# Other matmuls in TensorE's wait during the expert routing of a two-layer trunk

**Profile.** One profiled execution on the slowest core, in us unless ns is written; L12 is line 12 of the kernel. 1 busy time (PEld: TensorE's weight loads), 2 busy tenths in 40 slices (PEclk: granted clock), 3 DMA queues, 4 the chain that ended last, 5 costly groups with the idle time before them and its releaser, 6 DMA issues.

```text
span 1598.6 us, 23293 instructions
## 1 busy us (share of the span) xinstructions
PE 1552.1 (97%) x8975; PEld 1334.6 (83%) x8975; DVE 1122.5 (70%) x995; ACT 919.0 (57%) x856; POOL 40.9 (3%) x66
## 2 busy tenths in 40 slices
PE   6999999899999999998899999999999999999996
PEld 6889998899988889997688788887887878878784
DVE  5636465544446455565688888888889888888885
ACT  5544433433435545344577676766767677767673
POOL 3000000000001000001000000000000000000000
PEclk9999999999999999999999999999999999999998
DMA  9544444655455544436898999989999899999991
GB/s 310 185 158 134 157 159 145 221 177 183 143 182 175 171 132 158 133 133 198 303 341 281 367 328 337 368 301 364 330 336 367 300 366 327 336 367 328 340 349 55
DMA packets 285550, 401.30 MB, mean 251 GB/s; under 512 B 15144, under 2 KB 218032, under 8 KB 285488
## 3 DMA queue, kind: packets, MB, share of 16 engines
q1 hardware_dynamic: 284208, 398.20, 74.0%
q0 software_dynamic: 1280, 2.24, 0.4%
HBM read 399.29 MB, written 1.05 MB: 250 GB/s over the span
## 4 chain that ended last, share of the span: by engine, by line
PE 91%; DVE 5%; issue 1%; ACT 1%; DMA 1%; POOL 0%; POOLq 0%; SPq 0%; DVEq 0%; ACTq 0%
PE ps L1406 28%; PE ps L1408 27%; PE ps L1407 27%; DVE w_lo L1204 3%; PE ps L1747 2%; PE ps L1740 1%; PE ps L1509 1%; DVE xres L1246 1%; PE ps L1534 1%; PE ps L1510 1%; DMA raw<-in_w_in 1%; PE ps L1520 0%; PE ps L1667 0%; DVE hn L903 0%; PE ps L1760 0%
## 5 line engine op out<-in xcount | busy, mean ns | idle before, releaser
L1204 DVE TENSOR_TENSOR w_lo<-raw,w_hi 128x2048 fp32r<-128x2048 f32 x261 | 596.9, 2292 | 98.8 <-ACT w_hi L770 96.1
L770 ACT CAST w_hi<-raw 128x2048 fp32r<-128x2048 f32 x260 | 497.5, 1913 | 224.3 <-PE ps L1408 224.3
L1406 PE MATMUL ps<-act_hi,w_hi 128*128 128x256 f32 x1120 | 318.8, 285 | 2.8 <-DVE act_lo L911 2.8
L1407 PE MATMUL ps<-act_lo,w_hi 128*128 128x256 f32 x1120 | 316.7, 283 | 0.0
L1408 PE MATMUL ps<-act_hi,w_lo 128*128 128x256 f32 x1120 | 316.7, 283 | 0.0
L1406 PE MATMUL ps<-w_hi,xs_hi 128*128 128x512 f32 x708 | 286.3, 404 | 3.0 <-DVE w_lo L1204 3.0
L920 DVE TENSOR_TENSOR w_lo<-raw,w_hi 128x2048 fp32r<-128x2048 f32 x80 | 182.8, 2290 | 146.1 <-ACT w_hi L580 146.0
L1408 PE MATMUL ps<-w_hi,xs_lo 128*128 128x512 f32 x708 | 279.4, 395 | 0.0
L1407 PE MATMUL ps<-w_lo,xs_hi 128*128 128x512 f32 x708 | 279.2, 394 | 0.0
L580 ACT CAST w_hi<-raw 128x2048 fp32r<-128x2048 f32 x80 | 152.3, 1908 | 166.0 <-PE ps L1408 159.3
L1406 PEld LDWEIGHTS ps<-act_hi,w_hi 128*128 128x128 f32 x1120 | 214.6, 192 | 6.4 <-issue 2.6
(11 more groups left out here) (295 smaller groups left out, 1783.5 us busy)
## 6 DMA issues: line engine op xcount, KB each, us to landing
raw<-in_moe_w SPq DMA_DIRECT2D x348, 512.0 KB, 8.7
raw<-in_moe_w SPq DMA_DIRECT2D x88, 1024.0 KB, 9.7
raw<-in_w_in SPq DMA_DIRECT2D x36, 1024.0 KB, 6.0
raw<-in_w_gate SPq DMA_DIRECT2D x24, 1024.0 KB, 5.1
raw<-in_ffn_w SPq DMA_DIRECT2D x44, 512.0 KB, 4.7
raw<-in_ffn_w SPq DMA_DIRECT2D x11, 1024.0 KB, 5.0
raw<-in_w_o SPq DMA_DIRECT2D x8, 1024.0 KB, 5.1
raw<-in_w_pb SPq DMA_DIRECT2D x4, 1024.0 KB, 5.1
```

Of the source, the lines that this page charges most:

```text
L770: act.copy(w_hi[:, slot, :], src).then_inc(e_hi[t], 1)
L1204: dve.tensor_tensor(w_lo[:, slot, :], raw[:, 3 * t + fs, :] if src is None else src, f32(w_hi[:, slot, :]), ALU.subtract).then_inc(e_lo[t], 1)
L1406: pe.matmul(o, a_hi, b_hi, start=start, stop=False, skip_group_check=True)
L1407: pe.matmul(o, a_hi, b_lo, start=False, stop=False, skip_group_check=True)
```

**Old kernel.**

- time of the kernel, median of 2 runs: 1604.49 us
- span of the profiled execution: 1598.6 us
- TensorE matmuls busy: 1552.1 us (97%), 8975 records
- TensorE weight loads busy: 1334.6 us (83%)
- VectorE busy: 1122.5 us (70%)
- ScalarE busy: 919.0 us (57%)
- chain of waits that ended last, TensorE's share: 91%
- read from HBM: 399.29 MB

**Computes.**

```python
def moe_swiglu(h, w_router, w1, w3, w2):
    logits = (h @ w_router).astype(jnp.float32)
    top_vals, top_idx = lax.top_k(logits, TOP_K)
    top_w = jax.nn.softmax(top_vals, axis=-1)
    gate = jnp.sum(jax.nn.one_hot(top_idx, N_EXPERTS, dtype=jnp.float32) * top_w[..., None], axis=-2)
    gate = gate.astype(h.dtype)
    out = jnp.zeros_like(h)
    for e in range(N_EXPERTS):
        out = out + gate[..., e:e + 1] * swiglu(h, w1[e], w3[e], w2[e])
    return out

def reference(x, ...):
    for l in range(DEPTH):
        h = rms_norm(x, g_mix[l])
        x = x + hybrid_mixer(h, ...)
        h = rms_norm(x, g_ffn[l])
        i = l // 2
        if l % 2 == 0:
            x = x + swiglu(h, ffn_w1[i], ffn_w3[i], ffn_w2[i])
        else:
            x = x + moe_swiglu(h, w_router[i], moe_w1[i], moe_w3[i], moe_w2[i])
    return rms_norm(x, g_final)
```

**Patch.** The first call of `keep_warm`, twelve bf16 matmuls of 384 moving columns, is replaced by 80 float32 matmuls of 80 to 128 columns and 60 fp32r matmuls of 88 to 176 columns. They write the same bank; they read the normalised hidden state `hn` and its split transpose `act_hi`, `act_lo`. The second call, of six, stays.

```diff
+            def fill_f32(width, count):
+
+                for i in range(count):
+                    pe.matmul(ps[:, 3, 0:width], hn[:, i % TT, (i // TT % KD) * P:(i // TT % KD + 1) * P],
+                              hn[:, (i + 1) % TT, 0:width], start=True, stop=True, skip_group_check=True)
+
+            def fill_f32r(width, count):
+
+                for i in range(count):
+                    pe.matmul(ps[:, 3, 0:width], act_hi[:, i % KD, 0:P], act_lo[:, (i + 1) % KD, 0:width],
+                              start=True, stop=True, skip_group_check=True)
+
...
             ins.then_inc(r_logit, 1)
-            keep_warm(12)
+            fill_f32(88, 36)
+            fill_f32(80, 24)
+            fill_f32(96, 12)
+            fill_f32(128, 8)
+            fill_f32r(88, 24)
+            fill_f32r(176, 12)
+            fill_f32r(128, 12)
+            fill_f32r(96, 12)
             pe.wait_ge(r_chosen, 1)
```

**Estimate beforehand.** TensorE was taken to bound the kernel behind the wait: fillers of likeliest 24.5 us less the 2.52 us wait delay it about 22 us, from 1604.49 to 1626.5 us, slower by 1.4%, range 1618 to 1636.

**Outcome.** Run time went up by 1.4%.

The changed kernel takes 1626.54 us (median of 2 runs, 1624.90 and 1628.18) against 1604.49 us: 22.05 us more, a ratio of 1.0144 with a 95% interval of 1.0126 to 1.0162. It is slower, by less than 2%.

The account below looks back on a forecast made before the run.

Parts of the forecast that it names:

- The mechanism that the prediction named: In TensorE's wait for the choice of experts: fillers outlast the wait, so TensorE reaches the ranks about 22 us later.
- its own sum for the fillers: 80 float32 and 60 fp32r fillers in the wait for the experts' choice: together 21 to 26 us, likeliest 24.5.
- The wait as a budget: Between the first old filler (760.67) and the matmul on the chosen experts (763.19), a filler can use 2.52 us.
- The cost of a float32 filler: 80 float32 fillers in the wait: two records each, 160 records at 0.093 to 0.118 us, 15 to 19 us.
- The upper figure: Cost of a float32 record: 0.118 us, from 32 records of 128 columns that take 3.81 us.
- Its reason: Float32 fillers: fewer columns help little because the weights must be loaded; 8-column records still cost 0.093 us each.
- The cost of an fp32r filler: 60 fp32r fillers in the wait: one record each at 0.093 to 0.12 us, 5.6 to 7.2 us, an estimate.
- Its case for the upper end of its range: Fp32r fillers below 256 columns could cost as much as float32 or more, 0.24 us each: about 1636 us.
- Nothing gives it back: Behind the wait, in the expert stage, nothing recovers the delay of about 22 us.
- The support that the prediction gave: Expert stage: TensorE busy 199.79 of 200 us from 900 us on; weight loads wait 228.6 and 132.8 us for splits.
- loads and splits ahead of TensorE had stopped already: Behind the wait: loads and splits that could run ahead had stopped, with a DMA share of 0.07 at 775-780 us.
- The prediction's strongest case against itself: Expert stage limited by transfers, DMA share 1.00, so full buffers absorb the delay: 1605 us; no separate chance given.

**Why the prediction came out as it did.**

The cause of the slowdown is shown: fillers of 24.61 us stand in a wait of 2.52 us, and the 22.09 us that are left delay all the work of the experts, to the end of the kernel; 22.05 us were measured. With only 14 such fillers, which end just inside the wait, the kernel took 1601.28 us, beside 1604.34 for the kernel before; with the 80 float32 ones alone 1619.91 us, 15.48 us over it. The mechanism that the prediction named, fillers longer than the wait whose excess arrives at the end, was right, though not all that it gave in support. That its 1626.5 us met the measured 1626.54 us to its last digit is luck: its own sum for the fillers ran from 21 to 26 us, with the 24.5 picked near the upper end without a division into its terms, and the two timed runs are 3.28 us apart.

- The wait as a budget. The prediction took the 2.52 us of the kernel before, between the first old filler and the matmul on the chosen experts, as all that a filler can use. This held: with fillers that fit, the distance from the logits' transposes to that matmul was 2.74 us, as before the change; with the float32 ones alone the time past the wait (15.45 us) was the time lost (15.48 us).
- The cost of a float32 filler. The prediction took two records for each matmul and, from four records with 8 columns and from a gather with 128, 0.093 to 0.118 us for each record, so 15 to 19 us. Measured were 0.112 us and 17.89 us. The upper figure was a misreading: the 3.81 us of the gather's 32 records include the end of the last one, and from its first start to the next matmul (764.79 to 768.35) it is 0.111 us for each, which would have given 17.8 us. Its reason, that narrow matmuls are held by the load of their weights, was right: with 8 moving columns and 64 instead of 128 stationary ones a record took 0.107 instead of 0.214 us (both at half the clock), and all 140 fillers at their own widths but in bf16 took 6.27 us. The page "TensorE: Matmul & The Clock Gate" of the Trainium skill, section "LDWEIGHTS (loading the stationary operand)", has the load go by its columns at P / 1.2 ns, which gives 107 ns for 128; the trace has 112 ns at the full clock. At half the clock the runs have 214 ns for 128 columns and 107 ns for 64, so here the load goes with the granted clock, and the formula's 107 ns holds only for the upper of its two levels; the measurement decides.
- The cost of an fp32r filler. One record each at 0.093 to 0.12 us, 5.6 to 7.2 us, was called an estimate, since no full-height fp32r matmul under 256 columns was in the profile. Measured were 0.112 us and 6.72 us. Its case for the upper end of its range, that fp32r below 256 columns costs 0.24 us, did not come.
- What the clock did. The prediction had no step for it; its sum tacitly took the full clock for the new fillers. In the changed kernel that held, at 1.00 through all 24.61 us. But it was not safe: with 8 moving columns in place of 80 to 176 the granted clock fell to 0.50 after some 2 us of matmuls without a gap, a record took 0.214 us, and the kernel took 1646.94 us. Had the widths of the change been that small, the same sum would have missed by 20 us.
- Nothing gives it back. This held: the offset between the traces was 24.7 us at the first scatter and 24.5 us at the last matmuls, 2.65 us of which the profiled execution had before the fillers began. The support that the prediction gave was partly wrong. It pointed to TensorE busy 199.79 of 200 us from 900 us on, but right behind the gather TensorE is not always busy: in the window from 775 to 780 us it worked 3.40 of 5.00 us, and from the first matmul of expert 0 to the first scatter it is idle for 2.97 us, waiting for VectorE's low parts of the weights. There a delay could have been absorbed. It was not: after the change the same stretch again has 2.97 us idle, because a cast of weights waits until TensorE has released the slot of the split copy (the casts' idle time that TensorE ended is 224.3 us before and 224.4 us after), so that loads which come early don't help. The prediction also said that loads and splits ahead of TensorE had stopped already, from a DMA share of 0.07 at 775 to 780 us. When the wait began they had not; in the changed kernel the transfers still ran at a share of 0.58 over the float32 fillers, and only then stood at 0.00. The load queue's longest wait grew from 10.6 to 25.3 us.
- The prediction's strongest case against itself was that the transfers limit the expert stage, so that full buffers absorb the delay and the time stays at 1605 us. The same offset rules it out.

**What to carry to other kernels.**

A filler is free only up to the end of the wait in which it stands: take that end from the timeline, and count a filler by its records and by what really holds each, which for narrow float32 and fp32r matmuls is the load of the stationary operand and not the moving columns. Where TensorE sets the pace behind the wait, every microsecond past it arrives at the end. And ask first what the filler is worth: with none in this wait the kernel took 1603.54 us against 1604.43 us for the one before, no difference that could be measured, though the clock did fall for about 3 us and expert 0 began 0.86 us later in the trace.

**What the runs showed of the hardware.**

- A float32 or fp32r matmul with 128 stationary columns, each with a load of its own, started 0.112 us after the one before it per record, about the same for 80 to 176 moving columns; with 8 moving columns at half the clock it was 0.214 us, and with 64 stationary columns 0.107 us.
- The same widths in bf16 took 0.045 us each. The page "TensorE: Matmul & The Clock Gate" of the Trainium skill, in "Weight-path perf modes — Fast Weight Load (FWL) and DoubleRow", has weights that are not float32 load about twice as fast when there are 128 of them; bf16 matmuls at less than half of 0.112 us, with 128 stationary columns loaded for each, are in line with it (such a load has a mean of 99 ns in the profile against 192 ns in float32), while the fp32r ones, at 0.112 us, behaved as float32.
- TensorE's clock fell from 2.4 to 1.2 GHz under matmuls of 8 columns that followed each other without a gap, with weight loads busy all the time. That an engine is busy in the profile doesn't tell its clock; look at the granted clock of the stretch.
- How long the clock stays at half after a pause differs between executions of the same code: until about 757.5 and about 761.7 us in the two traces, which made 1.21 us from the first transpose of `hn` to that of the logits.
